# A quarter of the output projection among attention's products, and normalisations on GpSimd

**Profiler page.** One profiled execution on the slowest core, in us unless ns is written; L12 is line 12 of the kernel. 1 busy time (PEld: TensorE's weight loads), 2 busy tenths in 40 slices (PEclk: granted clock), 3 DMA queues, 4 the chain that ended last, 5 costly groups with the idle time before them and its releaser, 6 DMA issues. The chain is left out here.

```text
span 1875.7 us, 24370 instructions
## 1 busy us (share of the span) xinstructions
PE 1861.4 (99%) x9112; PEld 1539.6 (82%) x9112; DVE 1126.4 (60%) x1601; ACT 674.7 (36%) x1037; POOL 405.5 (22%) x319
## 2 busy tenths in 40 slices
PE   9999999999999999999999999999999999999999
PEld 8888888888888888888888677888888888888887
DVE  6966666665556631157667874477666666655564
ACT  7432333323333533211223773363232332333332
POOL 2043422242103110002211410001334223411030
PEclk9999999999999999999999999999999999999999
DMA  5355445446866433334332630233554544368663
GB/s 183 112 197 188 149 154 178 143 149 229 326 198 195 135 118 119 132 127 135 137 126 87 203 83 13 73 107 113 197 195 141 177 155 164 129 251 304 219 195 135
DMA packets 225724, 298.63 MB, mean 159 GB/s; under 512 B 15601, under 2 KB 122297, under 8 KB 225618
## 3 DMA queue, kind: packets, MB, share of 16 engines
q1 hardware_dynamic: 211136, 264.32, 41.5%
q0 software_dynamic: 6272, 18.14, 2.9%
q10 hardware_dynamic: 8210, 14.75, 2.0%
HBM read 208.23 MB, written 92.59 MB: 160 GB/s over the span
## 5 line engine op out<-in xcount | busy, mean ns | idle before, releaser
L744 PE MATMUL ps<-hThi,whi 128*128 128x512 f32 x888 | 347.1, 391 | 0.2 <-DVE hid L1776 0.2
L745 PE MATMUL ps<-hTlo,whi 128*128 128x512 f32 x888 | 346.1, 390 | 0.0
L746 PE MATMUL ps<-hThi,wlo 128*128 128x512 f32 x888 | 346.1, 390 | 0.0
L744 PE MATMUL ps<-whi 128*128 128x512 f32 x616 | 240.4, 390 | 0.0
L745 PE MATMUL ps<-wlo,whi 128*128 128x512 f32 x616 | 240.1, 390 | 0.0
L746 PE MATMUL ps<-whi,wlo 128*128 128x512 f32 x616 | 240.0, 390 | 0.0
L744 PEld LDWEIGHTS ps<-hThi,whi 128*128 128x128 f32 x888 | 166.8, 188 | 34.9 <-issue 0.9
L746 PEld LDWEIGHTS ps<-hThi,wlo 128*128 128x128 f32 x888 | 166.8, 188 | 34.7
L745 PEld LDWEIGHTS ps<-hTlo,whi 128*128 128x128 f32 x888 | 166.8, 188 | 33.9
L744 PE MATMUL ps<-hXhi,whi 128*128 128x512 f32 x480 | 187.2, 390 | 0.9 <-issue 0.9
L1748 DVE TENSOR_TENSOR wlo<-raw,whi 128x512 fp32r<-128x512 f32 x176 | 128.8, 736 | 98.1 <-ACT whi L1298 98.1
(11 more groups left out here) (223 smaller groups left out, 2816.5 us busy)
## 6 DMA issues: line engine op xcount, KB each, us to landing
hid_scratch<-hid SPq DMA_DIRECT2D x132, 256.0 KB, 3.3
raw<-ffn_w_gate SPq DMA_DIRECT2D x44, 512.0 KB, 3.8
raw<-ffn_w_up SPq DMA_DIRECT2D x44, 512.0 KB, 4.9
wdb<-ffn_w_down SPq DMA_DIRECT2D x44, 512.0 KB, 4.1
wd_scratch<-wdb SPq DMA_DIRECT2D x88, 256.0 KB, 4.4
raw<-hid_scratch SPq DMA_DIRECT2D x80, 256.0 KB, 2.7
rawx<-hid_scratch SPq DMA_DIRECT2D x74, 256.0 KB, 2.8
raw<-w_in SPq DMA_DIRECT2D x28, 512.0 KB, 5.1
```

The source lines that it names most:

```text
L744: pe.matmul(dst, ahi, bhi, start=first, stop=False, skip_group_check=onto)
L745: pe.matmul(dst, ahi, blo, start=False, stop=False, skip_group_check=onto)
L746: return pe.matmul(dst, alo, bhi, start=False, stop=last, skip_group_check=onto)
```

**Old kernel.**

| what | value |
|---|---|
| time, median of 3 (lowest to highest) | 1878.41 us (1877.81 to 1878.97) |
| span of the profiled execution | 1875.7 us |
| TensorE busy | 1861.4 us (99%) |
| VectorE busy | 1126.4 us (60%) |
| ScalarE busy | 674.7 us (36%) |
| GpSimd busy | 405.5 us (22%) |
| first scores of attention | at 1030.4 us |
| first product of the output projection | at 1141.0 us |

**Reference program.**

```python
    # (after the first feed-forward block)
    h = rms_norm(x, mix_norm_g[l])
    proj = h @ w_in[l]
    aq, ak, av, hq, hf, hi, hg = jnp.split(proj, PROJ_SPLITS, axis=-1)
    aq = rms_norm(aq.reshape(B, S, ATTN_HEADS, ATTN_HEAD_DIM), attn_q_norm_g[l])
    ak = rms_norm(ak.reshape(B, S, ATTN_HEADS, ATTN_HEAD_DIM), attn_k_norm_g[l])
    attn_out = chunked_band_attention(aq, ak, av, attn_rel_bias[l])   # 9 chunks of 64 keys
    ...
    ro = hgrn2_chunkwise(rq, rk, rv, jnp.log(f).reshape(shp))
    ro = rms_norm(ro, hgrn_out_norm_g[l]) * jax.nn.silu(hg.astype(jnp.float32).reshape(shp))
    hgrn_out = ro.reshape(B, S, HGRN_WIDTH).astype(x.dtype)
    x = x + jnp.concatenate([attn_out, hgrn_out], axis=-1) @ w_out[l]
    h = rms_norm(x, ffn2_norm_g[l])
    x = x + 0.5 * swiglu_ffn(h, ffn2_w_gate[l], ffn2_w_up[l], ffn2_w_down[l])
```

**Change tried.** The first pass over the output's columns 0 to 511 is split. Its four feature tiles that come from the recurrence (12 products for each of 8 token tiles, a quarter of the projection) run within attention's steps 6 to 21, one token tile in two steps, through bank 7, with a turn, a rounding (`fhi`), a remainder (`flo0`, `flo1`) and an addition to `xs` of their own. The pass behind attention keeps the other four feature tiles. The turned queries and keys and the turned reciprocals move to bank 6, which the values use. The order of the weight pieces changes, pieces 4 and 5 are split at attention's end, and `cath` is loaded by SyncE's queue in two parts. GpSimd normalises queries and keys of pairs 1 to 3 and the outputs of pairs 0 to 2, where VectorE did.

```diff
+OUT_PIECES = ((2, 0), (3, 0), (2, 1), (3, 1), (0, 0), (1, 0), (0, 1), (1, 1))
+FILL_STEP = tuple(6 + 2 * t for t in range(TT))
+FILL_PARTS = {(0, 1): (0,), (1, 0): (1,), (1, 1): (2, 3)}
+SHARED, FILL_BANK = 6, 7
 # TensorE
             def values(w):
...
+                pe.wait_ge(qkT_ready, 4 + in_shared["halves"])
+                if in_shared["rcps"]:
+                    pe.wait_ge(rcp_ready, 2 * in_shared["rcps"])
...
-            def turn_half(p, n):
+            def turn_half(p, n, w, place):
...
+                pe.wait_ge(outT_ready, 2 * (w - 3 + place) + 2)
+                in_shared["halves"] += 1
...
+            def turn_fill(t):
+                if t in (0, 4):
+                    pe.wait_ge(cat_loaded[t // 4], 16)
+                if t:
+                    pe.wait_ge(fill_added, t)
+                b = FILL_BANK * HALF
+                for k in range(4):
+                    mm = pe.transpose(ps[:, b + k * P:b + (k + 1) * P],
+                                      cath[:, CAT_ORDER[t], k * P:(k + 1) * P], ident[:, :])
+                mm.then_inc(fill_turned, 1)
+            def fill(w, place):
+                for t, first in enumerate(FILL_STEP):
+                    if (w, place) == (first, 0):
+                        turn_fill(t)
+                    for k in FILL_PARTS.get((w - first, place), ()):
+                        if k == 0:
+                            pe.wait_ge(fill_ready, t + 1)
...
+                        mm = three(bank(FILL_BANK), a, b, k == 0, k == 3)
+                        if k == 3:
+                            mm.then_inc(fill_done, 1)
             for w in range(STEPS + 2):
...
+                halves(w, 0)
+                fill(w, 0)
                 if 1 <= w <= STEPS:
                     turn(2 * w - 2)
-                halves(w, 0)
...
                 if w >= 2:
                     values(w - 2)
+                fill(w, 1)
                 if 1 <= w <= STEPS:
                     turn(2 * w - 1)
                 halves(w, 1)
...
+            for t in range(TT):
...
+                    for k in range(4):
+                        mm = three(dst, *out_operands(CAT_ORDER[t], 0, k), k == 0, k == 3)
...
+            for t in range(TT):
+                order = (4, 5, 6, 7, 0, 1, 2, 3) if t < TT - 1 else range(KT)
...
 # ScalarE, in the loop over units v
                 if 2 <= v < NV + 2 and by_scalar(v - 2):
                     take_turned(v - 2)
+                if v // 2 in FILL_STEP and v % 2 == 0:
+                    fill_hi(FILL_STEP.index(v // 2))
...
+                if v in (NV - 2, NV - 1):
+                    act.wait_ge(fill_done, TT)
+                    split(P_OUT + 4 + v - (NV - 2))
 # VectorE, in the loop over units v
-                if early:
-                    copy_turned(v - 2)
-                    norm_qk(v // NU + 1, 0)
...
+                if v % 2 and v // 2 - 1 in FILL_STEP:
+                    fill_add(FILL_STEP.index(v // 2 - 1))
+                if v % 2 == 0 and v // 2 in FILL_STEP:
+                    fill_lo(FILL_STEP.index(v // 2))
...
+                if v in (NV, NV + 1):
+                    split(P_OUT + 4 + v - NV)
...
-                    if v % NU in (10, 11):
-                        norm_out(p, v % NU - 10)
 # GpSimd
+                    if p:
+                        pool.wait_ge(qk_rstd, n + 1)
+                        v = (qin, kin)[w].rearrange("p t (h d) -> p (t h) d", d=DH)
+                        r = rsq[:, w, :].unsqueeze(2).to_broadcast([P, 16, DH])
+                        pool.tensor_tensor(v, v, r, ALU.mult).then_inc(qk_normed, 1)
+            def norm_out(p):
+                pool.wait_ge(row_loaded, 32 * (p + 1))
+                pool.wait_ge(outT_ready, NU * (p + 1))
+                for g in range(2):
+                    cols = slice(HALF * (1 - g), HALF * (1 - g) + HALF)
+                    pool.tensor_tensor(catT[:, p, cols], catT[:, p, cols], rowr[:, p % 2, cols], ALU.mult)\
+                        .then_inc(out_normed, 1)
```

More of the change, by code:

```diff
@@ L182, with weight_slot @@
 CAT_ORDER = (4, 5, 6, 7, 0, 1, 2, 3)
+OUT_PIECES = ((2, 0), (3, 0), (2, 1), (3, 1), (0, 0), (1, 0), (0, 1), (1, 1))
+FILL_STEP = tuple(6 + 2 * t for t in range(TT))
+FILL_PARTS = {(0, 1): (0,), (1, 0): (1,), (1, 1): (2, 3)}
+SHARED, FILL_BANK = 6, 7
+def weight_slot(m):
+    return slot(P_OUT + (m - P_OUT) % 2) if m >= P_OUT + 4 else slot(m)
 def unit(v):
@@ L267, in build @@
             sums = keep("sums", [P, 3, HALF], where=c)
+        with ExitStack() as c:
+            keep("clear_of_gain", [P, D], where=c)
+            flo1 = keep("flo1", [P, HALF], F32R, c)
         gain = keep("gain", [P, D])
@@ L304, in build @@
             PT = keep("PT", [P, SLOTS, BAND], where=c)
-            used = 4 * (4 * T + 2 * TT * P + 4 * BAND + 3 * SLOTS * BAND)
+            fhi = keep("fhi", [P, 2, HALF], F32R, c)
+            used = 4 * (4 * T + 2 * TT * P + 4 * BAND + 3 * SLOTS * BAND + 2 * HALF)
             keep("clear_of_hT_and_y", [P, (4 * 2 * KT * T + 4 * 2 * D - used) // 4], where=c)
@@ L311, in build @@
             rowr = keep("rowr", [P, 2, T], where=c)
+            flo0 = keep("flo0", [P, HALF], F32R, c)
         with ExitStack() as c:
@@ L374, in bank @@
             return ps[:, b * HALF:b * HALF + n]
-        x_loaded = [sem(f"x_loaded{t}") for t in range(TT)]
+        x_moved = [sem(f"x_moved{t}") for t in range(TT)]
         ident_loaded = sem("ident_loaded")
@@ L430, in build @@
         u_added = sem("u_added")
-        x_saved = [sem(f"x_saved{t}") for t in range(TT)]
         row_done = sem("row_done")
@@ L490, in build @@
         out_normed = sem("out_normed")
-        cat_loaded = sem("cat_loaded")
+        last_normed = sem("last_normed")
+        cat_loaded = [sem(f"cat_loaded{s}") for s in range(2)]
+        fill_turned = sem("fill_turned")
+        fill_hi_ready = sem("fill_hi_ready")
+        fill_ready = sem("fill_ready")
+        fill_done = sem("fill_done")
+        fill_added = sem("fill_added")
         pool_passed = sem("pool_passed")
@@ L653, in _, with out_pieces @@
             wo = w_out[0].rearrange("(q k p) c -> q p k c", p=P, k=2)
-            def out_pieces(h):
-                for q in range(4):
-                    piece(P_OUT + 4 * h + q, 0, wo[q][:, :, h * HALF:(h + 1) * HALF], 2)
+            def out_pieces(first):
+                for i in range(first, first + 4):
+                    q, h = OUT_PIECES[i]
+                    piece(P_OUT + i, 0, wo[q][:, :, h * HALF:(h + 1) * HALF], 2)
             def stored(n):
@@ L708, in _ @@
             load_v(0)
+            sp.wait_ge(ro_stored, 16 * HH)
+            for g in range(2):
+                rows = slice(4 * (1 - g), 4 * (1 - g) + 4)
+                sp.dma_start(cath[:, rows, :], ro_d.rearrange("(t p) c -> p t c", p=P)[:, rows, :])\
+                  .then_inc(cat_loaded[g], 16)
             load_v(1)
-            out_pieces(1)
+            out_pieces(4)
             for p in range(2, PAIRS):
@@ L1094, in values, with turn_rcp @@
                 mm.then_inc(unit_out, 2)
-            def turn_rcp(p, g=None):
+            in_shared = {"halves": 0, "rcps": 0}
+            def turn_rcp(p, w, place, g=None):
                 tiles = slice(0, TT) if g is None else slice(4 * (1 - g), 4 * (1 - g) + 4)
                 pe.wait_ge(rcp_ready, 2 * (p + (g or 0)) + 1)
+                b = FILL_BANK if g else SHARED
+                if g:
+                    pe.wait_ge(fill_added, TT)
+                else:
+                    pe.wait_ge(outT_ready, 2 * (w - 3 + place) + 2)
+                    in_shared["rcps"] += 1
                 m = 2 * (tiles.stop - tiles.start)
-                pe.transpose(ps[0:m, 7 * HALF:7 * HALF + P], rcp[:, p % 2, tiles, :].rearrange("p t h -> p (t h)"),
+                pe.transpose(ps[0:m, b * HALF:b * HALF + P], rcp[:, p % 2, tiles, :].rearrange("p t h -> p (t h)"),
                              ident[:, :]).then_inc(rcp_turned, 1)
-            def turn_half(p, n):
+            def turn_half(p, n, w, place):
                 if p >= 2 and n == 0:
                     pe.wait_ge(rcp_ready, 2 * (p - 2) + 2)
+                pe.wait_ge(outT_ready, 2 * (w - 3 + place) + 2)
+                in_shared["halves"] += 1
                 pe.wait_ge(qk_normed, 2 * p + n // 2 + 1)
@@ L1117, in halves @@
                 if 1 <= p < PAIRS and (step, place) == (2, 0):
-                    turn_rcp(p - 1)
+                    turn_rcp(p - 1, w, place)
                 if p == PAIRS - 1 and (step, place) == (4, 1):
-                    turn_rcp(p, 0)
+                    turn_rcp(p, w, place, 0)
                 if p + 1 < PAIRS:
@@ L1129, in idle_turns @@
                     pe.transpose(ps[:, 5 * HALF:5 * HALF + P], ident[:, :], ident[:, :])
+            def turn_fill(t):
[15 more added lines that the diff above has]
+                            pe.wait_ge(fill_ready, t + 1)
+                            if t == 0:
```

(157 more changed lines are left out.)

27 lines of the change are left out of this document (11 added, 16 removed).

**Forecast.** TensorE was taken as the limit in attention and the projection, so moved work hides in nothing. The terms 22 - 22 + 4 + 3 + 1 + 1 - 3 gave +6 us, to 1884.4 us, between 1878 and 1891 us.

**After the run.** About level: a run takes 0.26% more time than it did.

The kernel with the change takes 1882.78 us (median of 9 runs, 1882.61 to 1883.51), the kernel before 1878.03 us (1877.55 to 1878.97): 4.75 us more, a ratio of 1.0026 with a 95% interval of 1.0016 to 1.0035. The profiled execution has a span of 1881.4 us, and its own time was 1883.36 us.

A forecast was written before the change was run, and what follows sets the result against it.

The forecast's parts named there:

- TensorE is the limit, and its granted clock is full: Attention and first half of output projection: TensorE busy 25.53 of 26.30 us per head pair and 46.00 of 46.00 us, full clock.
- 96 products of 0.23 us leave the projection and come back in attention: 22 - 22: 8 tiles of 12 products moved from projection to attention: 22 us added to attention, 22 us taken from the projection.
- 32 more transposes: +4 us: Added turns of the recurrence's output, which the second half still needs as before: eight take 1.06 us, 32 about 4 us.
- Waits behind the moved tile's rounding and remainder: three of 1 us, +3 us: Moved tiles in attention: where ScalarE first copies a probability tile, an estimated 1 us wait, three times.
- The shared bank: +1 us: Attention: values share a bank with turned queries and keys and wait for ScalarE's copy of a half, estimated 1 us overall.
- Two early weight splits at attention's end: +1 us: Attention's end: two weight splits come early onto ScalarE and VectorE, costing an estimated 1 us.
- Normalisations off VectorE: -3 us: Attention: VectorE's normalisations, behind part of the idle 0.77 us per pair, go to GpSimd; 3 us back, first pair's gaps included.
- The other side: the moved products cover attention's waits, and the time ends near 1874 us: Products cover some 6 us of attention's idle against 4 us of transposes, new waits hidden; faster by over 0.2% given 0.12.

**Why the time came out so, and where the forecast's steps missed.**

The change made the kernel 4.75 us slower (1878.03 to 1882.78 us), and 1884.4 us had been forecast. The direction and the total were near; the terms that made up the total were not.

The main cause is the PSUM bank that the change takes for the moved work. Sharing it makes the kernel slower with nothing moved at all, and the moved work adds little on top, in part because it stands where the waits for the bank would be. Bank 7 held the turned queries, keys and softmax reciprocals; the change gives it to the moved products and puts those turns into bank 6, where attention's values are accumulated. Taken apart on the chip: GpSimd's normalisations and SyncE's load of the recurrence's output, with nothing moved and bank 7 kept, took 1876.28 us, 1.8 us under the kernel before (ratio 0.9993, 0.9984 to 1.0002, so that gain is only likely). The same with the turns in the values' bank took 1881.66 us, 5.4 us more; its trace has the values waiting nine times for the copy out of their bank, 4.7 us of TensorE's time, and the run with bank 7 kept has no such wait. The moved work on top of that took 1882.78 us, 1.1 us more. -1.8, +5.4 and +1.1 make the 4.75. One trace of each, from the first scores of attention to the projection's first turn for the second feed-forward block, gives -1.4, +4.8 and +2.0 us (167.10, 165.71, 170.55 and 172.58 us), so each part is known to a microsecond or so.

The split is in this order of parts. What the moved work would cost with a bank of its own was not run, and it may be well over 2 us. In the changed kernel TensorE has 4.8 us more to do in these stretches (26.5 us in, 21.7 us out), and only four of the nine waits are left, 1.9 us: part of the added work lies over the others. With 24 of the 32 transposes in attention left out, only 1.1 us of their 2.6 us came back, and the 1.6 us of waits that grew or appeared in that trace are all for copies out of the shared bank.

The kernel guards the bank as a whole, and so keeps to the rule of the Trainium skill ("PSUM — Partial Sum Buffer", section "PSUM bank collisions raise a hardware error"): guard PSUM by bank and 32-partition quadrant, not by address. By that rule another set of columns in bank 6 would not have spared the wait. No run here left such a guard out; the traces show only what the guard costs, 0.3 to 0.9 us at nine of the sixteen copies.

The steps, one by one:

- *TensorE is the limit, and its granted clock is full.* Right: in the changed kernel it is busy 131.26 of 137.77 us in attention and 34.81 of 34.81 us in the first part of the projection, at granted clock 1.00. The idle time of under 0.8 us per pair was that of the two middle pairs; attention as a whole had 5.84 us.
- *96 products of 0.23 us leave the projection and come back in attention: 22 - 22.* Right for what leaves: 56.54 us became 34.81 us, 21.7 us less. What comes in costs less than its length, since part of it covers waits: leaving 72 of the 96 out brought 13.0 us, not 16.3.
- *32 more transposes: +4 us.* Their length is right (four take 0.44 to 0.50 us, eight times), their price isn't. 24 of those in attention left out brought 1.1 us, 24 of the later ones 0.6 us within the runs' spread, where their length is 2.6 us. They stand between a copy's start and the turn or product that needs it. What those in attention cover are waits for the shared bank, so with a bank of its own the forecast might have held here; that was not run.
- *Waits behind the moved tile's rounding and remainder: three of 1 us, +3 us.* Missed: one wait of 0.68 us in the whole trace. It is at a place that the step named, where ScalarE copies a probability tile first, but in the two other cases TensorE had already waited 0.65 us for the shared bank just before, and that covered it.
- *The shared bank: +1 us.* This is the step that failed most: 5.4 us when nothing lies over it (4.8 us by the traces). It counted ScalarE's copies of halves only. The turned reciprocals, whose copy VectorE starts only after the maxima of the step, cost 0.94 us twice and 0.45 us once, as much as all six halves together (2.3 against 2.4 us).
- *Two early weight splits at attention's end: +1 us.* Missed: from the last scores to the first product of the projection it is 11.09 us, before it was 11.10 us.
- *Normalisations off VectorE: -3 us.* The right mechanism, over-sized: 1.8 us at most. The waits behind VectorE (0.40 us per pair, twice, and 0.83 us in the first pair) did go, and two others came up, 0.53 us in the first pair and 0.65 us, in place of 0.19 us, in the second.
- *The other side: the moved products cover attention's waits, and the time ends near 1874 us.* The covering is real, since the same products in one group instead of three took 4.3 us more (1887.11 us). But it was spent on the change's own waits: without the moved work attention's idle time would be 9.4 us (114.01 us with 104.63 busy), with it 6.5 us, and before it was 5.8 us.

That the forecast of +6 us came so near the result of +4.75 us is in good part luck. A term that was about 4 us too small (the bank) stood against terms that were 6 to 7 us too large together (8 us for transposes, rounding waits and splits, where the moved work cost 1.1 to 2.0 us on top of the shared bank), and a gain that was 1 us too large.

**What to carry to other kernels.**

When work is to be laid into another stage, count what it displaces: a buffer or bank taken from an off-path user and shared with a user on the path turns a free latency into a wait, here at nine of sixteen uses and for 5 us, where the moved work on top cost 1 to 2 us. Costs that fall in the same place cover each other, so the price of one part depends on which others are in. A filler instruction's price here was its length less the wait behind it, and leaving it out told it; where it stands counts as much as how long it is (4.3 us between one place and three). A part that moves work to another engine should be tried alone and with its loads where they will be: the same normalisations read +0.3 us and -1.8 us against before, with one load's queue and time between them (attention took 111.76 and 109.17 us in the two traces, though the intervals of the two ratios overlap).

**What the runs showed of the hardware.**

- GpSimd took 1.90 us for a 128x1024 product whose second operand is broadcast along rows of 64, and 2.36 us for one with both operands full. Its group in the changed kernel (count, busy us, mean ns):

```profile
L2553 POOL TENSOR_TENSOR y<-y,rsq 128x1024 f32<-128x1024 f32 x3 | 5.7, 1904 | 0.2
```

- VectorE's operations in attention kept their length while GpSimd did these: the probability copy took 0.822 us before and 0.821 after, the maxima of 640 columns 0.812 and 0.814 us, and the longest copy 0.826 us in both. The Trainium skill ("SBUF — State Buffer", section "SBUF: two separate sides") says that VectorE and GpSimd block each other through a shared port pair where VectorE runs a two-port mode or has two inputs in SBUF; these two read their main input from PSUM, and the durations agree with it.
- A change of shape has a price on TensorE: from the first 512-column product after products of 128 columns to the next it is 0.32 to 0.34 us, against 0.23 us within the group.
- The next pair's queries (0.5 MB) landed 4.0 us after issue in the kernel before, where a 2 MB load had been issued 7.8 us ahead of them, and 7.2 us after issue in the run with the normalisations alone, where it had been issued 3.6 us ahead. TensorE then waited 1.90 us at that place, and 0.65 us with that load on SyncE's queue and 12 us ahead. That the two loads held each other up is the likely reading; no run changed the load's time alone, or its queue alone.
